# A two-layer encoder kernel: layer 0's output projection opens with three jobs instead of two, reciprocals of two attention units move, and layer 1 drains a bank between rotary sines

## What was changed

In layer 0's output projection the first three jobs (A, B and a third one, in A and B halves or in C and D) are interleaved, where it was two; each later job waits for the bank of the job three before it. VectorE makes three `mix_lo` tiles ahead of the last attention outputs instead of two, and makes the `w_lo` of jobs 20 and 21 at other places in its order; ScalarE makes the `w_hi` of job 20 earlier. The reciprocals of the sums of units 2 and 3 (and the scaling that follows) stand inside the rotations of query tiles 3 and 4, where they stood after the next drain. In layer 1 the four sines of the query tile are cut in two and two, with the drain of the mixer's step 3 between them.

```diff
-            bank = "AB"[m % 2] if l == 0 else "AB"[m % 3] if m % 3 < 2 else "CD"[upper]
+            bank = "AB"[m % 3] if m % 3 < 2 else "CD"[upper]
...
-            return T + 2 * P if l and f in (F_ATTN[l], F_CONV[l]) else 0
+            return (T, T + 2 * P)[l] if f in (F_ATTN[l], F_CONV[l]) else 0
...
+                    third = ("A", AT_OUT + 1)
+                    def all_open(n):
+                        for s, k in (("A", AT_OUT), ("B", AT_OUT), third):
+                            out_pieces(s, k, (n,), first=(s, k) == ("A", AT_OUT))
...
-                    both(3)
+                    for s in "AB":
+                        out_pieces(s, AT_OUT, (3,), first=s == "A")
+                    pe.wait_ge(lo_made["A"].sem, lo_made["A"].done(l, AT_OUT + 1))
+                    out_pieces(*third, range(4))
+                    all_open(4)
                     attn_sums()
-                    both(4)
+                    all_open(5)
                     factor_spread(l, F_ATTN[l], "C", n_own)
-                    both(5)
                     conv_sums()
-                    both(6)
+                    out_pieces("A", AT_OUT, (6, 7), first=True)
                     factor_spread(l, F_CONV[l], "D", n_own)
-                    both(7)
-                    for i in range(1, 4):
-                        for s in "AB":
-                            ready(s, l, AT_OUT + i)
-                            out_pieces(s, AT_OUT + i, range(KT))
+                    out_pieces("B", AT_OUT, (6, 7))
+                    out_pieces(*third, (6, 7))
+                    for m in range(3, KT):
+                        (s, k), (s_freed, k_freed) = slot_of(2 * AT_OUT + m), slot_of(2 * AT_OUT + m - 3)
+                        pe.wait_ge(lo_made[s].sem, lo_made[s].done(l, k))
+                        pe.wait_ge(emptied[s_freed].sem, emptied[s_freed].done(l, k_freed))
+                        out_pieces(s, k, range(KT))
...
                     out_low(UNITS[l] - 1)
+                    w_high(l)
...
                     square(l, mix[:, 3, :], 6)
-                    w_high(l)
...
-                    z_sines(l, 1)
                     mixer_sides(0)
                     mixer_end(0)
+                    z_sines(l, 1, part=slice(0, 2))
+                    mixer_step(3)
+                    z_sines(l, 1, part=slice(2, None))
                     z_rope(l, 1)
-                    mixer_step(3)
...
                         z_sines(l, 3 + n)
+                        for t in range(TILES):
+                            norm(n + 2, t)
                         z_rope(l, 3 + n)
...
-                        if n + 1 < UNITS[l]:
+                        if n + 1 < UNITS[l] and n not in (1, 2):
                             for t in range(TILES):
                                 norm(n + 1, t)
...
-                            mixer_low(0)
-                            mixer_low(1)
+                            for i in range(N_LOW_FIRST):
+                                mixer_low(i)
...
-                    for i in range(N_LOW_FIRST - 1, 5):
-                        mixer_low(i)
+                    mixer_low(3)
+                    w_low(l, 20)
+                    mixer_low(4)
...
                     add_mixed_square(l, 7)
-                    w_low(l, 20)
...
+                    if m == 0:
+                        w_low(l, 21)
                     dve.wait_ge(scaled.sem, scaled.done(l, m))
                     nc.vector.tensor_tensor(dst, dst, t_attn, ALU.add).then_inc(added.sem, 1)
...
-                    if m + 21 < 28:
+                    if m and m + 21 < 28:
                         w_low(l, m + 21)
```

More of the change, by code:

```diff
@@ L819, in _ @@
                         out_pieces(s, AT_OUT, range(N_LOW_FIRST), first=s == "A")
-                    def both(n):
-                        for s in "AB":
-                            out_pieces(s, AT_OUT, (n,), first=s == "A")
-                    both(3)
+                    for s in "AB":
[3 more added lines that the diff above has]
+                    all_open(4)
                     attn_sums()
-                    both(4)
+                    all_open(5)
                     factor_spread(l, F_ATTN[l], "C", n_own)
-                    both(5)
                     conv_sums()
-                    both(6)
+                    out_pieces("A", AT_OUT, (6, 7), first=True)
                     factor_spread(l, F_CONV[l], "D", n_own)
-                    both(7)
-                    for i in range(1, 4):
-                        for s in "AB":
-                            ready(s, l, AT_OUT + i)
-                            out_pieces(s, AT_OUT + i, range(KT))
+                    out_pieces("B", AT_OUT, (6, 7))
[5 more added lines that the diff above has]
+                        out_pieces(s, k, range(KT))
                 else:
@@ L1507, in z_cosine, with z_sines @@
                                         ALU.mult).then_inc(z_cos.sem, 1)
-            def z_sines(l, r):
+            def z_sines(l, r, part=slice(None)):
                 n = z_cols(l, r)
@@ L1519, in z_sines @@
                     sines = (sin_from, cos_sin_own[:, 1, :])[r]
-                    for to, of in ((0, 32), (32, 0), (64, 96), (96, 64)):
+                    for to, of in ((0, 32), (32, 0), (64, 96), (96, 64))[part]:
                         ins = nc.vector.tensor_tensor(zrot[r % 2][to:to + 32, 0:n], z[r % 4][of:of + 32, 0:n],
                                                       sines[of:of + 32, :], ALU.mult)
-                    ins.then_inc(z_sin.sem, 1)
+                    if part.stop is None:
+                        ins.then_inc(z_sin.sem, 1)
             def z_rope(l, r):
```

## The computation

```python
a = rmsnorm(h, attn_norm_g[i])
z = a @ w_in[i]
q, k, v, gb, gc, u = jnp.split(z, SPLITS, axis=-1)
...
o_attn = bidir_gqa(q, k, v)                       # QK-norm, axial rotary, softmax
o_conv = gb * dwconv3(gc * u, mix_conv_w[i])
mixed = jnp.concatenate([rmsnorm(o_attn, attn_out_g[i]), rmsnorm(o_conv, conv_out_g[i])], axis=-1)
h = h + mixed @ w_out[i]
f = dwconv3(rmsnorm(h, ffn_norm_g[i]) @ w_up[i], ffn_conv_w[i])
g, up = jnp.split(f, 2, axis=-1)
h = h + (jax.nn.silu(g) * up) @ w_down[i]
h = h + jax.nn.sigmoid(h @ w_ple_gate[i]) * (p[i] @ w_ple_proj[i])
```

## The kernel as it stood

| what | value |
|---|---|
| median of three executions | 854.26 us (851.89 to 855.06) |
| the profiled execution's own time | 854.26 us |
| its span, slowest core (core 1) | 852.5 us (cores 848.0 to 852.5) |
| TensorE matmuls, busy | 830.0 us, 97% |
| VectorE, busy | 547.5 us, 64% |
| ScalarE, busy | 349.1 us, 41% |
| TensorE's longest waits, core 1 | 8.4 us for the first `w_lo`, 2.5 for `in_lo`, 2.0 for `mix_lo`, 1.2 for `conv_in_win`, 0.9 for `conv_in` (layer 1), 0.9 for `pt_lo`, 0.8 for `conv_in` (layer 0) |
| layer 0's output projection on TensorE | 168.07 to 219.38 us |

### One profiled run, no edit

The page is one execution under the profiler, slowest core; times in us unless marked ns, Lnnn a source line. Parts: engine busy times, 40 slices in busy tenths (PEclk is TensorE's granted clock), DMA queues, the critical chain, the costliest instruction groups (busy, mean ns, idle before and its releaser), DMA issues.

```text
span 852.5 us, 12055 instructions; the slowest of 8 cores (848.0 to 852.5 us)
## 1 busy us (share of the span) xinstructions
PE 830.0 (97%) x4641; PEld 713.6 (84%) x4641; DVE 547.5 (64%) x1012; ACT 349.1 (41%) x607; POOL 15.4 (2%) x17
## 2 busy tenths in 40 slices
PE   4999999999999999999999999999999999999998
PEld 3888788878888888888888888888877889999998
DVE  4589998979777777532777776535456865634521
ACT  6356778734444444211444443324223473311210
POOL 0000000000000000000000000000130000000000
PEclk9999999999999999999999999999999999999999
DMA  8342211224233334331233334422039748997961
GB/s 240 119 139 62 75 50 50 56 69 124 75 99 98 100 99 131 107 100 58 84 93 96 99 118 136 141 75 75 25 128 322 240 116 268 308 325 259 308 215 54
DMA packets 31976, 113.75 MB, mean 133 GB/s; under 512 B 5168, under 2 KB 5680, under 8 KB 31664
## 3 DMA queue, kind: packets, MB, share of 16 engines
q1 hardware_dynamic: 31920, 112.98, 42.3%
HBM read 111.22 MB, written 0.44 MB: 131 GB/s over the span
## 4 chain that ended last, share of the span: by engine, by line
PE 86%; DVE 8%; ACT 2%; DMA 2%; issue 1%; SPq 1%; DVEq 0%; ACTq 0%
PE psA L553 10%; PE psB L553 10%; PE psB L554 10%; PE psA L554 10%; PE psA L555 10%; PE psB L555 10%; PE psA L563 10%; PE psB L563 9%; DMA h<-in_x 1%; DVE w_lo L1407 1%; PE psC L646 1%; PE psC L647 1%; PE psD L657 1%; PE psC L595 1%; PE psA L657 1%
## 5 line engine op out<-in xcount | busy, mean ns | idle before, releaser
L969 ACT CAST w_hi<-raw 128x1024 fp32r<-128x1024 f32 (+1 forms) x92 | 101.1, 1100 | 111.2 <-PE psA L555 63.4
L1407 DVE TENSOR_TENSOR w_lo<-raw,w_hi 128x1024 fp32r<-128x1024 f32 (+1 forms) x92 | 119.6, 1300 | 4.2 <-ACT w_hi L969 4.0
L553 PE MATMUL psA<-in_hi,w_hi 128*128 128x512 f32 x280 | 111.5, 398 | 10.9 <-DVE w_lo L1631 8.4
L553 PE MATMUL psB<-in_hi,w_hi 128*128 128x512 f32 x280 | 110.9, 396 | 0.0
L555 PE MATMUL psA<-in_hi,w_lo 128*128 128x512 f32 x280 | 110.1, 393 | 0.0
L554 PE MATMUL psA<-in_lo,w_hi 128*128 128x512 f32 x280 | 110.0, 393 | 0.0
L554 PE MATMUL psB<-in_lo,w_hi 128*128 128x512 f32 x280 | 109.3, 390 | 0.0
L555 PE MATMUL psB<-in_hi,w_lo 128*128 128x512 f32 x280 | 109.3, 390 | 0.0
L1283 ACT ACTIVATE mix<-mix,vc 128x512 f32<-128x512 f32 (+1 forms) x88 | 48.8, 554 | 136.4 <-DVE mix L1450 80.6
L553 PEld LDWEIGHTS psA<-in_hi,w_hi 128*128 128x128 f32 x280 | 53.0, 189 | 21.6 <-DVE w_lo L1631 8.4
L555 PEld LDWEIGHTS psA<-in_hi,w_lo 128*128 128x128 f32 x280 | 53.1, 190 | 11.3
(11 more groups left out here) (274 smaller groups left out, 1411.2 us busy)
## 6 DMA issues: line engine op xcount, KB each, us to landing
raw<-in_w_up SPq DMA_DIRECT2D x88, 512.0 KB, 3.8
raw<-in_w_down SPq DMA_DIRECT2D x32, 704.0 KB, 5.9
raw<-in_w_in SPq DMA_DIRECT2D x34, 512.0 KB, 6.9
raw<-in_w_out SPq DMA_DIRECT2D x16, 512.0 KB, 4.3
raw<-in_w_gate SPq DMA_DIRECT2D x16, 512.0 KB, 6.4
h<-in_x SPq DMA_DIRECT2D x4, 512.0 KB, 9.2
mix<-in_w_proj SPq DMA_DIRECT2D x2, 1024.0 KB, 7.4
mix<-mix SPq DMA_DIRECT2D x20, 64.0 KB, 2.0
```

The source lines that it names most:

```text
L553: nc.tensor.matmul(out, hi_w, hi, start=first, stop=False)
L969: nc.scalar.copy(w_hi[g % PARTS][:].rearrange("p k n -> p (k n)")[:, 0:n], raw[ring_of(l, s, k)][:, 0:n]).then_inc(hi_made[s].sem, 1)
L1407: nc.vector.tensor_tensor(w_lo[i][:].rearrange("p k n -> p (k n)")[:, 0:n], raw[ring_of(l, s, k)][:, 0:n], w_hi[i][:].rearrange("p k n -> ...
```

## Expected

TensorE was taken to bound the kernel almost everywhere, with VectorE the limit behind mix_lo. Sum: 854.3, 0 at the output projection, + 1.7 for moved clock loss, - 0.5 of small change: 855.0 us, range 852.3 to 857.0.

## On the chip

New time over old: 1.0058, so slower.

The changed kernel took 859.7 us (median) where the kernel before took 853.65 us in the same series: ratio 1.0058, with a 95% interval of 1.0046 to 1.0070. It is slower by about 5 us. The ratio compares undisturbed executions only, while the two medians are over all nine: one or both dies of the chip sometimes run at a lower clock, whatever the kernel.

What follows compares the result with a forecast made beforehand.

Steps and rivals of the forecast that it cites:

- TensorE's 2.0 us for mix_lo, and the fall of the clock behind it, would be won: Layer 0's output projection: 2.00 us wait and some 1.7 us of clock loss won, TensorE finishing some 3.5 us sooner.
- VectorE's first drain would start 1 us sooner: Layer 0's output projection: the drain of job 0 starts about 1 us sooner than 185.20.
- Then VectorE would wait for the second factor and for w_hi, and in_hi would be uncovered by 0.8 us: First drain, output projection: VectorE waits for both; w_lo moved ahead of the additions uncovers about 0.8 us for in_hi.
- The last in_lo would come about when it came, and TensorE would wait some 3 us for it: End of the output projection: last in_lo, before at 223.73, comes about unchanged; TensorE waits some 3 us ahead of it.
- The clock would fall behind it, for 1.7 us: Behind the wait for the last in_lo: the granted clock falls again, for another 1.7 us.
- In attention the 0.89 us would stay: Before the turn of unit 3: VectorE does the same work before the same pt_lo, so the 0.89 us wait stays.
- In layer 1 the wait would only move: Layer 1's mixer: bank freed sooner, but scores still wait for the rotated queries, so the 1.16 us moves there.
- The rival that the start explains it: Rival from a follow-up run: loss is start luck, 0 to 2.8 us for first in_lo; stages as before; no chance given.

Runs made afterwards that it cites:

- Two variants: Changed kernel with job 21's low weights after drain 0's additions again: 884.72 us; kernel before with only the third mix_lo tile ahead of the last attention outputs: 885.65 us.
- the run that had kept the three-job opening: The changed kernel with job 21's low weights made after the two additions of drain 0 again: 884.72 us, ratio 0.9978 to the kernel before.

## Review

### Why the prediction was partly right, and where it failed

The main cause of the measured 5 us: VectorE's drains of layer 0's output projection became the pace. The change let TensorE finish the projection 0.3 to 1.8 us sooner, but VectorE's eight drains, which have no gap between them from the second to the last job's, started and advanced later, so TensorE stood 2.7 us for the last `in_lo` on every core, and on two of eight the clock fell behind that wait. The stage from the output projection to the down projection grew by 2.8 us on average. With seven of VectorE's operations in those drains cut short the changed kernel took 853.2 us, ratio 0.998 instead of 1.006, and that stage 3.2 us shorter; the same cut in the kernel before left its stage as it was (ratio 0.999). The smaller share is layer 1's, 1.5 us on average: with its old order put back the changed kernel took 859.0 us, ratio 1.0046.

- **TensorE's 2.0 us for mix_lo, and the fall of the clock behind it, would be won.** Half right. The third `mix_lo` was ready, but next in the program stands the first piece of job B, and B's bank was still held by the last mixer job, whose drain VectorE had not reached: 1.4 us of waiting. The prediction gave that bank nothing, and so TensorE finished at most 1.8 us sooner, not 3.5. The fall of the clock did go: before, it cost six of the eight cores 1.5 us, and in the changed kernel it came behind the 1.4 us wait on none.
- **VectorE's first drain would start 1 us sooner.** This is the step that failed. It started at 185.91 instead of 185.20 us, on cores whose projection began together; against a core of the kernel before whose clock had held it was 2.2 us later (17.8 instead of 15.6 us after the first `mix_hi` matmul). The 1.4 us for bank B were missing in the sum, and six pieces of the third job, of 0.68 us each, now stand ahead of job A's end, where the prediction counted four: together 2.8 us. One piece of job B and the spread of the second factor, which now follow it, give back about 1.0 us. So 1 us sooner becomes, by this estimate, 0.8 us later; 0.7 was measured. This was worked out from the timelines and not tested by a run of its own.
- **Then VectorE would wait for the second factor and for w_hi, and in_hi would be uncovered by 0.8 us.** Right: 0.29, 0.26 and 0.79 us in the trace, drain 0 in 5.95 us instead of 4.33. With the low weights of job 21 back behind the additions it took 4.72 us. The Trainium skill, page "TensorE: Matmul & The Clock Gate", section "Architectural detail: the array is 16× 32×32, not 1× 128×128", calls VectorE's queue a strict FIFO; the trace agrees, for the additions stood behind those low weights until 188.99 us.
- **The last in_lo would come about when it came, and TensorE would wait some 3 us for it.** The wait was 2.7 us, but that it matches is luck: TensorE reached that input 1.3 us sooner, not 3.5, and the input came 1.8 us later, not at its old time. Of these 1.8 us, 0.7 come from the start of the drains and 1.6 from drain 0, less 0.5 us, since VectorE no longer idles before the last drain (the six drains up to it took 30.04 us before and 29.53 after). They were entered as 0; the longer first drain was foreseen, so the miss is that of the start, 0.7 us later instead of 1 us sooner.
- **The clock would fall behind it, for 1.7 us.** It fell on two of eight cores, and there it cost 3.2 us (177.2 instead of 174.0), as it stayed at 0.50 for over 6 us, not 3.4. Averaged it is 0.8 us. Why it stayed low for longer is not shown.
- **In attention the 0.89 us would stay.** A small miss: 0.5 us were left of it, and the stretch became 0.7 us shorter; where the other 0.3 us went was not traced.
- **In layer 1 the wait would only move.** Right in direction, wrong in price: VectorE's new order made the queries 0.3 us later, and one wait of 1.9 us stands where 1.2 us for the bank and shorter ones had been apart. Behind it the clock fell to 0.50 on seven of eight cores, 1.4 us each. Alone, this part cost a ratio of 1.0016. The prediction entered 0.

So the direction (slightly slower) and the limiting engine were right, and the size was not: 0.7 us forecast, about 5 measured. The terms missing are the 1.8 us of a later last `in_lo` and the 1.7 us of layer 1 (0.3 to 0.4 of a later score, the rest the fall of the clock on seven of eight cores). The mean core span grew by 3.7 us in the profiled executions and by 4.5 us over seven and 21 undisturbed ones (849.7 to 854.2), and the slowest core's by 4.8 us there, so the loss is common to the cores and not made by the slowest one; what differs between executions is how many cores see a fall of the clock.

The rival that the start explains it (waits for the first `in_lo` differ by up to 2.8 us from core to core) is out: from start to first score both kernels show the same spread, 60.0 to 63.0 and 59.7 to 63.7 us, and the stages that changed came out alike in every kernel that shared them and ran at the same level of clock, but for the falls of the clock.

### What to carry to other kernels

Before feeding the matrix engine sooner, lay the work of the engine that drains it end to end from the first drain to the operation that releases the next phase; if it has no gap left, only an earlier first drain or less work in it counts, and one more job interleaved ahead of it can delay that first drain. When a wait is taken away, ask for each operand and each bank of the very next instruction. And two waits of one microsecond are not one of two: behind a wait of 1.9 to 2.7 us the clock may fall, which cost another 1.3 to 3.2 us here.

### What the runs showed of the hardware

**Falls of the clock behind single waits.** The fall is to 0.50, that is 1.2 GHz. Counted are the cores of the profiled executions in which the kernel before takes some 854 us (the first series): the two kernels, and their variants in which the same wait stands.

| wait of TensorE | fell behind it, kernel named | in all |
|---|---|---|
| 1.4 us (bank B) | after: on 0 of 8 cores | 0 of 24 |
| 1.9 us (`q_st`) | after: 7 of 8 | 18 of 24 |
| 2.0 us (`mix_lo`) | before: 6 of 8 | 14 of 24 |
| 2.7 us (last `in_lo`) | after: 2 of 8 | 6 of 16 |

The same wait brings a fall in one execution and core and not in another (the 2.0 us on three to six of eight), and the 2.7 us wait had a smaller share than the 1.9 us one, so the length alone does not tell it. Core 6 of the kernel after, windows behind its wait for the last `in_lo`:

```profile
222.00:223.00 1.00, 0.51 (x2) 0.46 (x3) 1.00 (x4) 0.17 (x1) 0.00 (x0) 0.96 0.00 0
223.00:224.00 1.00, 1.00 (x3) 0.74 (x3) 0.07 (x5) 0.00 (x0) 0.00 (x0) 0.50 0.06 16
...
228.00:229.00 1.00, 1.00 (x6) 1.00 (x5) 0.00 (x0) 0.04 (x1) 0.00 (x0) 0.50 0.00 0
229.00:230.00 1.00, 1.00 (x4) 0.77 (x4) 0.02 (x1) 0.54 (x1) 0.00 (x0) 0.62 0.00 0
```

From 223 to beyond 229 us it stays at half, although TensorE is busy all the time; behind the wait in layer 1 it was back after some 3.5 us. "Busy" in a row is not the whole of it. The same page of the Trainium skill, section "What's actually happening", describes a gate with these two levels, half rate when idle and full when busy; the rows agree as to the levels, in every profiled execution of the first series.

**A third level in the second series.** Two variants ran in a second series; both profiled executions show 0.81 in stretches of 4 to 16 us on every core, one of them in this stage, and the kernel before took 886.7 instead of 854.4 us. The same page of the Trainium skill, section "Seeing it yourself", tells of a limiter at 13/16 of 2.4 GHz once three cores of a die run dense matmuls; the 0.81 agrees, but in the profiled executions of the first series eight cores ran such matmuls at mean clocks of 0.992 to 1.000, so that load alone does not bring it; whether the second series ran on another chip, or what else differed, is not known. For a change like this one it matters: with TensorE slower, VectorE no longer set the pace, and the wait for the last `in_lo` was gone in the run that had kept the three-job opening.
